# Hybrid decoder layer on eight cores: modulated x kept in DRAM, a new order of the side work, output projection between halves of the down projection, last down weights in K and V memory

**Trace summary.** The page is one execution under the profiler, slowest core; times in us unless marked ns, Lnnn a source line. Parts: engine busy times, 40 slices in busy tenths (PEclk is TensorE's granted clock), DMA queues, the critical chain, the costliest instruction groups (busy, mean ns, idle before and its releaser), DMA issues.

```text
span 2468.0 us, 34544 instructions; the slowest of 8 cores (2433.7 to 2468.0 us)
## 1 busy us (share of the span) xinstructions
PE 1519.6 (62%) x9159; PEld 723.8 (29%) x9320; DVE 1348.0 (55%) x2644; ACT 1084.3 (44%) x1557; POOL 683.1 (28%) x535
## 2 busy tenths in 40 slices
PE   1795388535766358753445677784577835963783
PEld 1343133322333223332222333331233313421331
DVE  4345255643546545654236686664778525824753
ACT  0023164422754337543544596863589701500330
POOL 2100365344533334211002222103211033304323
PEclk9785597767987569876557798996899978986897
DMA  9420453224422354213000465343122442523332
GB/s 256 77 50 22 121 124 85 74 75 114 95 58 58 103 137 101 76 58 133 3 4 9 104 127 103 99 139 122 47 70 71 120 159 87 153 77 135 108 107 85
DMA packets 125152, 231.23 MB, mean 94 GB/s; under 512 B 25299, under 2 KB 35332, under 8 KB 121894
## 3 DMA queue, kind: packets, MB, share of 16 engines
q1 hardware_dynamic: 105110, 187.72, 24.3%
q0 software_dynamic: 19280, 37.10, 9.7%
q10 hardware_dynamic: 576, 4.19, 0.6%
HBM read 233.91 MB, written 32.15 MB: 108 GB/s over the span
## 4 chain that ended last, share of the span: by engine, by line
PE 33%; DVE 24%; issue 14%; DMA 11%; POOL 9%; ACT 7%; DVEq 1%; SPq 1%; ACTq 0%; POOLq 0%
PE PP L734 28%; POOL ARENA L1867 6%; DVE ARENA L1355 5%; DVE OACC L1352 5%; DVE ARENA L1352 5%; DMA ARENA<-xt 4%; PE PP L738 4%; DVE ARENA L1349 4%; ACT ARENA L1155 2%; ACT ES L1155 2%; POOL ARENA L1925 2%; ACT WT L1155 1%; DMA KT<-w_ada 1%; DMA ARENA<-wfm 1%; DMA ARENA<-wd_s 1%
## 5 line engine op out<-in xcount | busy, mean ns | idle before, releaser
L734 PE MATMUL PP<-ARENA 128*128 128x512 bf16 (+4 forms) x4306 | 995.2, 382 | 269.2 <-POOL ARENA L1908 110.6
L1867 POOL TENSOR_TENSOR ARENA<-ARENA 128x512 f32<-128x512 f32 (+2 forms) x286 | 446.7, 1566 | 1157.4 <-ACT ARENA L1155 304.5
L734 PEld LDWEIGHTS PP<-ARENA 128*128 128x128 bf16 (+3 forms) x4408 | 422.4, 104 | 807.1 <-issue 483.3
L1155 ACT ACTIVATE ES<-PP 128x1024 f32<-128x1024 f32 (+3 forms) x320 | 285.7, 893 | 399.8 <-PE PP L738 206.5
L1155 ACT ACTIVATE WT<-PP 128x1024 bf16<-128x1024 f32 (+3 forms) x320 | 285.4, 892 | 88.8 <-PE PP L738 88.3
L1155 ACT ACTIVATE SP<-ES 128x1024 bf16<-128x1024 f32 (+3 forms) x320 | 296.7, 927 | 0.1
L1155 ACT ACTIVATE ARENA<-ARENA 128x512 f32<-128x512 f32 (+1 forms) x330 | 207.6, 629 | 155.2 <-DVE ARENA L1352 130.0
L1352 DVE TENSOR_TENSOR OACC<-OACC,FA 128x512 f32<-128x512 f32 (+3 forms) x304 | 216.2, 711 | 32.9 <-DVE FA L1349 1.7
L734 PE MATMUL PP<-QT,KT 64*128 64x512 bf16 (+3 forms) x640 | 130.1, 393 | 154.8 <-ACT WT L1155 152.8
L1352 DVE TENSOR_TENSOR OACC<-OACC,PP 128x512 f32<-128x512 f32 (+3 forms) x304 | 183.4, 603 | 31.6
L734 PE MATMUL PP<-VA,WT 128*128 128x65 bf16 x2176 | 132.4, 204 | 103.5 <-DVE OACC L1352 89.9
(11 more groups left out here) (99 smaller groups left out, 1285.5 us busy)
## 6 DMA issues: line engine op xcount, KB each, us to landing
ARENA<-wd_s SPq DMA_DIRECT2D x132, 256.0 KB, 2.9
ARENA<-xt SPq DMA_DIRECT2D x80, 256.0 KB, 2.7
ARENA<-wg_s SPq DMA_DIRECT2D x66, 256.0 KB, 2.7
ARENA<-wu_s SPq DMA_DIRECT2D x66, 256.0 KB, 2.7
ARENA<-w_ada SPq DMA_DIRECT2D x64, 256.0 KB, 2.9
ARENA<-wfm POOLq DMA_DIRECT2D x48, 256.0 KB, 5.0
ARENA<-wtm POOLq DMA_DIRECT2D x12, 1024.0 KB, 9.4
ARENA<-w_down SPq DMA_DIRECT2D x44, 256.0 KB, 3.1
```

The source lines that it names most:

```text
L734: return e.matmul(out, lhsT=lhsT, rhs=rhs, start=start, stop=stop)
L1155: return e.activation(out=out, in_=in_, func=func, bias=bias, scale=scale)
L1867: return e.tensor_tensor(out=out, in0=in0, in1=in1, op=op)
```

**Old kernel.**

- time, median of 3 runs: 2463.8 us (2458.2 to 2464.0)
- profiled execution, span of its slowest core: 2468.0 us (cores 2433.7 to 2468.0)
- mean granted TensorE clock, dies 0 and 1: 0.801, 0.793
- TensorE matmuls busy: 1519.6 us, 62%
- VectorE busy: 1348.0 us, 55%
- ScalarE busy: 1084.3 us, 44%
- GpSimd busy: 683.1 us, 28%
- DRAM read, written: 233.9 MB, 32.2 MB

**Task.**

```python
c_act = jax.nn.silu(c)
mod = c_act @ w_ada[l] + b_ada[l]
shift_a, scale_a, gate_a, shift_f, scale_f, gate_f = jnp.split(mod[:, None, :], N_MOD, axis=-1)
h = x * (1.0 + scale_a) + shift_a
y = hybrid_mixer(h, ...)      # below
x = layer_norm(DEEPNORM_ALPHA * x + (1.0 + gate_a) * y, ln1_g[l], ln1_b[l])
h = x * (1.0 + scale_f) + shift_f
y = conv_glu_ffn(h, ...)      # below
x = layer_norm(DEEPNORM_ALPHA * x + (1.0 + gate_f) * y, ln2_g[l], ln2_b[l])

def hybrid_mixer(...):
    proj = h @ w_in           # q, k, v of attention; q, k, v, gate rank 16, r of GLA
    # stick-breaking attention, per head and query block, strictly causal:
    z = q @ k.T * d ** -0.5
    log_one_minus = where(causal, log_sigmoid(-z), 0)
    tail = lax.cumsum(log_one_minus, axis=3, reverse=True) - log_one_minus
    w = where(causal, exp(log_sigmoid(z) + tail), 0)
    o_sb = head_rms_norm(w @ v) * sb_norm_g
    # gated linear attention in chunks, S_t = diag(a_t) S_{t-1} + k_t^T v_t, o_t = q_t S_t
    o_gla = head_rms_norm(gla_chunked(...)) * gla_norm_g * silu(g_r)
    return concatenate([o_sb, o_gla]) @ w_out

def conv_glu_ffn(...):
    gate, up = h @ w_ff_gate, h @ w_ff_up
    conv = sum(gp[:, i:i + S, :] * conv_w[i] for i in range(CONV_WIDTH)) + conv_b   # causal, width 3
    return (silu(conv) * up) @ w_down
```

**Patch.** Four things, with much of the order of the program around them.

- x of stages 1 to 3 is modulated ahead of its stage, one 128x512 tile at a time between other steps (`hc`), and the bf16 result is stored in DRAM (`H_S`); one transfer for each third (`load_h`) brings it into the buffer when its readers are done.
- The order of steps comes from a clock of estimated microseconds with durations for jobs, for how long a bank is held, and for pauses; each engine has an order of its own, with lags. Attention begins after two V blocks of stage 0; the steps are shared out within each stage. The 16 steps of halo attention (`hz` to `hw`) stand among the last part of the projections, ahead of the switch of the memory.
- The output projection and norm of tile t+1 (`d_rows`) stand between parts of the down projection of tile t (`f_rows`), with six row buffers `TK` for four and buffers of their own for `ONB` and `OT`. Gate, up and the first half of the down projection of tile 2 stand ahead of the end of attention.
- For tile 3 the down weights are read during gate and up into the memory that held K and V, which attention no longer needs, and its rows are done two half rows at a time.

GLA loses four vector products a pair (`KE`); their factor is applied after the state product instead.

```diff
-RATE = 1.08
-
+
+JOB_US = 2.972
+UNIT_US = 1.5
+UNIT_MIN_US = 3.662
+AHEAD = 0.03
+MG_LATE = 2
+SIDE = 0.4
...
+DVE_LAG = {
+    "srm": 6.63, "hc": 0.5, "g5": 0.0, "g12": 0.0, "g14": 0.0, "dN": 0.0, "fN": 0.5, "dS": 0.0, "fS": 0.0,
...
+PAUSE_US = {'dX': 13.0, 'hT': 12.0, 'hX': 10.0, 'fD': 1.0}
...
+FM_NAMES = ["LR", "GK0", "GK1", "GQ0", "GQ1", "Q0", "K0", "K1", "Q1", "K2", "K3", "Q2", "Q3"]
...
+NTK = 6
...
+    def order(self, lag):
+
+        late = [t + (lag.get(x[1][0], 0.0) if x[0] == "S" else 0.0) for x, t in zip(self.items, self.at)]
+        return [self.items[i] for i in sorted(range(len(late)), key=lambda i: (late[i], i))]
...
+def macro(t):
+
+    out = []
     if t == 0:
-        out.append(("cvh",))
-    for n in ("LR", "GK0", "GK1"):
-        out += [("fm", t, n, 0), ("fm", t, n, 1)]
-    for n in ("GQ0", "GQ1"):
-        out.append(("fm", t, n, 0))
+        out += [[("cv", 0)], [("cv", 1)], [("cvh",)], [("cv", 2)]]
+    for hf in range(2):
+        out += [[("fm", t, n, hf)] for n in ("LR", "GK0", "GK1")]
+    out += [[("tm", t, "GV", j)] for j in range(8)]
+    for n in ("GQ0", "GQ1", "Q0"):
+        out.append([("fm", t, n, 0)])
         if t == 0:
-            out.append(("hfm", n))
-    out += [("tm", t, "GV", j) for j in range(8)]
-    for n in ("Q0", "Q1", "Q2", "Q3"):
-        out.append(("fm", t, n, 0))
+            out.append([("hfm", n)])
+    out += [[("fm", t, "K0", 0)], [("fm", t, "K0", 1)]]
+    for j in range(4):
+        out.append([("tm", t, "R", j), ("sr", 4 * t + j), ("srm", 4 * t + j)])
+    if t == 0:
+        out.append([("hr",), ("hsr",), ("hsrm",)])
+    out += [[("fm", t, "K1", 0)], [("fm", t, "K1", 1)], [("fm", t, "Q1", 0)]]
+    if t == 0:
+        out.append([("hfm", "Q1")])
+    out += [[("fm", t, "K2", 0)], [("fm", t, "K2", 1)]]
+    for hf in range(2):
+        out += [[("tm", t, "V", 4 * hf + j)] for j in range(4)] + [[("fm", t, "K3", hf)]]
+        if t < 3:
+            out.append([("hl", t + 1, hf)])
+    for n in ("Q2", "Q3"):
...
+def d_rows(t, j):
+
+    out = [("dT", t, j), ("dT", t, j + 1)]
+    for r in (j, j + 1):
+        out += [("dO", t, r, 0), ("dO", t, r, 1), ("dS", t, r), ("dR", t, r), ("dN", t, r)]
+    return out
+
+
+def f_rows(t, gi):
+
+    out = []
+    for g in (gi, gi + 1):
+        for c in range(11):
+            out.append(("fD", t, g, c))
+            if g == 0 and t < 3 and c % 3 == 1:
+                out.append(("dW", t + 1, c // 3))
+        out.append(("fU", t, g))
+        for j in sorted({j for j, _ in FGROUPS[t][g]}):
+            if all(any((j, hf) in x for x in FGROUPS[t][:g + 1]) for hf in range(2)):
+                out += [("fS", t, j), ("fR", t, j), ("fN", t, j), ("fW", t, j)]
+    return out
...
-FGROUPS = {t: ([[(0, 0), (1, 0)], [(0, 1), (1, 1)], [(2, 0), (3, 0)], [(2, 1), (3, 1)]] if t < 2 else
-               [[(j, hf) for j in range(4) for hf in range(2)]]) for t in range(4)}
+FGROUPS = {t: ([[(0, 0), (1, 0)], [(0, 1), (1, 1)], [(2, 0), (3, 0)], [(2, 1), (3, 1)]] if t < 3 else
+               [[(j, 0), (j, 1)] for j in range(4)]) for t in range(4)}
...
-    for s in macro_head(0):
-        pl.add(s, step_weight(s), step_jobs(s))
-    gla = macro_gla(0)
-    hv = macro_heavy(0)
-    for i, s in enumerate(hv):
-        pl.add(s, step_weight(s), step_jobs(s))
-        for g in gla[i:i + 1]:
-            for s2 in g:
-                pl.add(s2, step_weight(s2), step_jobs(s2))
...
-    stream += f_groups(0)
-    for t in (1, 2, 3):
-        stream += [[s] for s in d_steps(t)]
-        stream += f_groups(t)
...
-    after_unit = {("dL", t): LAST_OF[4 * t + 3] + 4 for t in range(4)}
...
+    c0 = cut(0, ("tm", 0, "V", 1))
+    pre, rest = macros[0][:c0], macros[0][c0:]
+    macros[0] = with_ahead(0, rest)
+    for t in (1, 2):
+        macros[t] = with_ahead(t, macros[t])
+    cuts = [0] + [cut(t, ("fm", t, "K3", 1)) for t in (1, 2, 3)]
+    stages = [macros[t][cuts[t]:] + macros[t + 1][:cuts[t + 1]] for t in range(3)]
+    last = list(macros[3][cuts[3]:])
...
+    last = spread(last, [[x] for x in hs[:hs.index(("hF",))]])
+    last.append([("sw",)])
+    last += [[x] for x in [("dL", 0)] + [("dW", 0, q) for q in range(4)] + hs[hs.index(("hF",)):] + [("dK", 0, j) for j in range(4)] + d_rows(0, 0) + d_rows(0, 2)]
+    tail = []
+    for t in range(4):
+        part = [("dX", t, kc) for kc in range(8)] + e_steps(t)
+        if t == 3:
+            es = part[8:]
+            part = part[:8]
+            for i, x in enumerate(es):
+                part.append(x)
+                if i % 9 == 5 and i // 9 < 6:
+                    part.append(("wk", i // 9))
+            part += f_rows(3, 0) + f_rows(3, 2)
+            tail += part
+            break
+        part += ([("dL", t + 1)] if t < 2 else []) + [("dK", t + 1, 0), ("dK", t + 1, 1)]
+        part += f_rows(t, 0)
+        if t == 2:
+            last += [[x] for x in part]
+            tail += [("dL", 3)] + d_rows(3, 0) + [("dK", 3, 2), ("dK", 3, 3)] + d_rows(3, 2) + f_rows(2, 2)
+        else:
+            part += d_rows(t + 1, 0) + [("dK", t + 1, 2), ("dK", t + 1, 3)]
+            part += f_rows(t, 2)[:12] + d_rows(t + 1, 2) + f_rows(t, 2)[12:]
+            last += [[x] for x in part]
+    stages.append(last)
+    tail = [[x] for x in tail]
...
+    for t, groups in enumerate(stages):
+        units = [i for i, u in enumerate(UNITS) if u.t == t]
+        weights = [max(sum(step_weight(s) for s in g), 0.02) for g in groups]
+        total, used, k, x = sum(weights), 0.0, 0, (1 if t == 0 else 0)
+        while k < len(groups) or x < len(units):
+            n = units[0] + x
+            if x < len(units) and n + 3 < NU and any(s not in pl.pos for s in needs(UNITS[n + 3])):
+                side = True
+            elif k >= len(groups):
+                side = False
+            else:
+                held = any(s[0] == "dL" and n - 1 < LAST_OF[4 * s[1] + 3] + 4 for s in groups[k])
+                at_side = max([pl.now] + [pl.ready(s) for s in groups[k]])
+                at_unit = max(pl.now, pl.last_it + UNIT_MIN_US)
+                share_u, share_s = x / len(units), used / total
+                if held:
+                    side = False
+                elif x >= len(units):
+                    side = True
+                elif share_s <= share_u:
+                    side = not (at_side > pl.now + SIDE and at_unit < at_side and share_u < share_s + AHEAD)
+                else:
+                    side = at_unit > pl.now + SIDE and at_side < at_unit and share_s < share_u + AHEAD
+            if side:
+                put(groups[k])
+                used += weights[k]
+                k += 1
+            else:
+                pl.it(n)
+                x += 1
...
+ACT_ITEMS, DVE_ITEMS, POOL_ITEMS, SP_ITEMS = [PL.order(x) for x in (ACT_LAG, DVE_LAG, POOL_LAG, SP_LAG)]
...
-        GU_ISSUE.setdefault(("dX", _t, 0), []).append(("G", _i))
-        GU_ISSUE.setdefault(("dX", _t, 0), []).append(("U", _i))
+        GU_ISSUE.setdefault(("dO", _t, 3, 1), []).append(("G", _i))
+        GU_ISSUE.setdefault(("dO", _t, 3, 1), []).append(("U", _i))
...
+    H_S = nc.dram_tensor("h_s", [9, P, 8, 512], BF16).ap()
...
-    TK = [cv.take([P, D], F32) for _ in range(4)]
+    TK = [cv.take([P, D], F32) for _ in range(NTK)]
+    ONB = [cv.take([P, D], BF16) for _ in range(2)]
+    OT = [cv.take([P, 8, 128], BF16) for _ in range(2)]
...
+    WDK = KTS[:, :].rearrange("p (f n) -> p f n", n=1024)
+    WDV = VAS[:, 0:6144].rearrange("p (f n) -> p f n", n=1024)
...
     def wait_converted(e, load):
-        e.wait_ge(sm["cv_d"], 4 * (load + 1))
-        e.wait_ge(sm["cv_p"], 4 * (load + 1))
+
+        if load < 3:
+            e.wait_ge(sm["cv_d"], 4 * (load + 1))
+            e.wait_ge(sm["cv_p"], 4 * (load + 1))
+        else:
...
-                    i = e.transpose(out=bank[:, x * 128:(x + 1) * 128], in_=KE[s][:, x, :], identity=IDB)
+                    i = e.transpose(out=bank[:, x * 128:(x + 1) * 128], in_=(KI if x >= 2 else KM)[s][:, x % 2, :], identity=IDB)
...
+                    if t < 3:
+                        wd = WDR[WD_IX[(t, gi, c, hf)] % NWD][:, f2, :]
+                    else:
+                        wd = (WDK[:, fc, :] if fc < 16 else WDV[:, fc - 16, :])[:, hf * 512:(hf + 1) * 512]
+                    i = mm(PB[B[keys[x]]][:, :], ACTT[:, fc, j * 128:(j + 1) * 128], wd, fc == 0, fc == NFC - 1)
...
+        def hc(i):
+            if i % 2 == 0:
+                src, dst, kc = later_tile(e, i)
+                if i == 24:
+                    e.wait_ge(su, 36)
+                vts(dst, src, MODP[:, 8 + kc:9 + kc], MODP[:, kc:kc + 1], ALU.mult, ALU.add).then_inc(sm["cv_d"], 1)
...
-            t, r = divmod(load, 3)
-            if t > 0:
-                is_full(TM_LAST[(t - 1, "R")] if r == 2 else TM_LAST[(t - 1, "V")])
...
-                for g in range(2):
-                    vstt(KE[s][:, g, :], GKT[:, g, ca], DSV[s][:, g, 1:2], EAB[:, g, :], ALU.mult, ALU.mult).then_inc(gd, 1)
```

(102 more changed lines are left out.)

454 lines of the change are left out of this document (271 added, 183 removed), and 4 rows, old and new, of the table sem_names.

**Outcome.** Run time went down by 13.7%.

The changed kernel takes 2126.5 us (median, 2121.6 us the fastest run) against 2463.3 us for the kernel before on the same chips: ratio 0.8633, 95% interval 0.8617 to 0.8650, 337 us less. One of its four runs took 2177.7 us, with one die at a lower clock; it is left out of the ratio.

The account below looks back on a forecast made before the run. No engine was held full; holes in TensorE's work bound the kernel. From 2464 us, minus 240 behind attention, plus 90 for moved work, minus 150 from holes made 2164, stated as 2170 us, range 2070 to 2290 us.

Parts of the forecast that it names:

- No engine full, the time is in holes: Whole run: TensorE busiest, near its limit where work lies ready; time lost in holes of 31.9 to 47.4 us matmuls per 100 us.
- Behind attention, 240 us less: After attention's end near 2000 us: two whole tiles of some 220 us each shrink to about 230 us in all, 240 less.
- 90 us for tile 2's work moved under attention: Gate, up and half the down projection of tile 2 move under attention, counted there as 90 us added.
- 150 us from holes under attention: Holes of modulation, of one read-back and of the sparse stretch at 1200 us together give back about 150 us.
- Modulation, counted at 111 us, TensorE's wait for GpSimd: Between two stages: the 110.6 us wait for GpSimd's modulation of x should nearly go.
- One read-back, counted at 37 us: One of three waits for attention outputs read back from DRAM, 37 of 115 us, given back.
- The sparse stretch near 1200 us, counted at 2 us: Stretch at 1200 us with hardly any side work on offer, included without its own figure in the 150 us given back.
- The way to the other side, a finer order in which TensorE waits in turn for other engines, 2490 us: Under attention, two PSUM banks carry all side work; waits at each step stretch every stage to 2490 us; slower, chance 0.04.
- The read-back of attention's outputs, from order and shared buffer: Three waits, 115.3 us, from a buffer shared with down projection and norm, load, projection, norm in a row; should nearly go.
- The wait before the transposes, to go in part: The 64.0 us wait before the transposes is the norm itself and should go in part.
- The lower clock in the holes makes the work slower: In the holes the clock falls to between 0.53 and 0.71, so what work there is also runs slower.

**Why the prediction was right, and where it was not.**

The forecast was 2170 us, in a range of 2070 to 2290 us, with faster at 0.94; measured are 2126.5 us, ratio 0.8633 (0.8617 to 0.8650). The main cause is that TensorE stands idle less at two kinds of places: in the feed-forward part, above all at the changes from one tile to the next, and where x was modulated in one piece behind its own transfers. With both put back the kernel takes 0.9609 of the time before (0.9580 to 0.9638), 240 of the 337 us; alone they cost 124 and 90 us. Of the 124 us, 59 are the output projection behind the whole of the tile before it and 20 the place of half of tile 2 behind attention, each put back alone. The 45 us left over belong to tile 3's down weights and row groups, which were not put back alone, or to the three acting together; no run parts them.

The rest, 96 us, is everything else in the change, and it is not taken apart in full. It holds only as long as each engine has an order of its own: without the lags the kernel with both causes back is 133 us slower, 1.5% slower than the kernel before. The choice of the next step by the clock of estimated times is worth 30 us alone (0.8756, 0.8713 to 0.8799). The earlier start of attention, the buffers of their own for the read-back and the shorter sum of GLA were not put back.

**No engine full, the time is in holes.** Right. The engines' busy times stayed (TensorE 1519.6 and 1528.2 us, the first with 161 of 9320 matmul records missing); TensorE's idle time fell from 948 to 597 us.

**Behind attention, 240 us less.** Right, 244 us: from 492 to 248 us between attention's last exponential and the end. The forecast had it from about 464 to 230 us and put the difference at 240. Both ends were too short, by 28 and 18 us, so part of the fit is luck. With the old order, tile 2 behind attention and tile 3's weights streamed, it was 429 us and the kernel 124 us slower.

**90 us for tile 2's work moved under attention.** Nearly: with this work alone put back, attention's part was 99 us shorter and the part behind it 120 us longer, 20 us in all (ratio 0.8714, 0.8654 to 0.8774). About a fifth of the work vanished into idle time, and the forecast had a quarter.

**150 us from holes under attention.** Too small, and this is the term that put the forecast 44 us high. The part up to attention's last exponential lost 99 us net; with 99 us of added work that is 198 us gained, not 150. The forecast named three holes for it, of which the first two, 111 and 37 us, already make 148 us, so that the third, the sparse stretch, was counted at 2 us. What the runs show on each, and on what the sum left out (these are losses when one thing is put back, and need not add up):

- **Modulation, counted at 111 us, TensorE's wait for GpSimd.** With the tiles of x put together again, still through DRAM, the kernel was 90 us slower. The engine named in the wait was the cause only in part: GpSimd and VectorE both waited for transfers of x, 136.7 and 138.0 us, one tile after the other through two buffers. In the chain of work of one such hole, transfers of x are 35% and GpSimd's own other work, mainly on the modulation vectors, 36%. VectorE held up attention's own steps meanwhile: with the tiles together its wait for x went from 32.0 to 148.9 us, and TensorE's for `OACC`, where VectorE adds up attention's outputs, from 25.2 to 72.3 us. The DRAM copy is what lets the tiles be modulated early; that they are spread over the stage is what gives the time.
- **One read-back, counted at 37 us.** With the output projection put behind the tile before it, attention ended 62 us later, though TensorE had no wait for a read-back ahead of that end. What was gained there is the work that now runs between the parts of the down projection, and the count of the wait was too low for it.
- **The start of attention, not counted at all.** Its first exponential came at 148.0 in place of 186.9 us, 39 us earlier. How much of it is gain is open, as part of the work ahead of it only moved (112 us of matmuls lay ahead of it before, 82 us after) and no run puts it back.
- **The sparse stretch near 1200 us, counted at 2 us.** It became shorter: 89.9 us of matmuls in 200 us before, 51.6 us in 100 us after (from 1050 us). One wait of 18.4 us for a mask is gone from it. The cause is open: with the halo attention ordered behind the switch of the memory the time was the same (0.8645), but its matmuls ran at nearly the same time, from 1040 in place of 1035 us.

**The way to the other side, a finer order in which TensorE waits in turn for other engines, 2490 us.** It is real, and the engines' own orders, which the forecast did not name, kept it off. With one order for all, the kernel is 119 us slower: ScalarE waits 296.0 us in place of 186.5 for side steps of TensorE, and TensorE 277.4 us in place of 170.3 for attention's exponentials. That is 2245 us and still inside the range; 2500 us was measured with the feed-forward part and the modulation put back as well. The lags are no gain over the kernel before, which had put partner steps apart by hand: ScalarE's same waits without the one at the start are 103 us before, 109 us after and 220 us with one order. The page on TensorE of the Trainium skill (TensorE: Matmul & The Clock Gate, section on the architectural detail of the array) says that ScalarE and VectorE work off their queues strictly first in, first out. By that rule a step whose partner is late holds all behind it, and two runs agree: 119 us for the one order, and 90 us for the tiles of x put together.

**The read-back of attention's outputs, from order and shared buffer.** The wait fell as forecast (115.3 to 22.1 us), but neither cause is shown alone. The old order with the new buffers gave 7.8 us, so the order by itself does not make the wait; the shared buffer was not put back. A third thing counts that the forecast did not have, the engines' own orders: with the feed-forward part and the modulation put back the wait is 8.1 us, and 63.9 us in three pieces once all engines, and the queue that issues the transfers, follow one order. The order was worth 59 us all the same (0.8871), in the units of attention at two changes of tile, where TensorE fell to 63 and 59 us of matmuls in 100 us.

**The wait before the transposes, to go in part.** Right, and it went further than in part: from 64.0 to 13.5 us. With the old order of the feed-forward part it was 26.1 us.

**The lower clock in the holes makes the work slower.** Right for the work in the holes, and worth next to nothing in the sum, which had no term for it. The same instruction, a matmul of query and key tiles of attention, took 575 ns in the thin stretch of the kernel before, where the clock was 0.50 to 0.64 (from 1125 to 1275 us), and 387 ns in the kernel after at a clock of 1.00 (from 1500 to 1600 us). The rows give the count, then busy us and mean ns:

```profile
L734 PE MATMUL PP<-QT,KT 64*128 64x512 bf16 x22 | 6.5, 575 | 26.0 <-ACT WT L1155 26.0
```

```profile
L868 PE MATMUL PP<-QT,KT 64*128 64x512 bf16 x36 | 7.0, 387 | 0.0
```

But little work lay in the holes. The mean clock rose from about 0.80 to 0.86, yet over the whole run this matmul took 431 ns before and 433 ns after, and the most frequent one, 128x128x512, 408 and 406 ns. The Trainium skill's page TensorE: Matmul & The Clock Gate, section on HAM oscillation, describes a kernel in which the clock falls to half while TensorE waits for a transfer, so that the work behind the wait starts at the lower clock. The rows agree: the clock is 0.64 at 53.6 us of matmuls in 100 us and 1.00 at 89.3 us, and the 575 ns were measured in a stretch that begins with a wait of 18.4 us for a transfer.

**What to carry to other kernels.**

Where a wait names an engine, ask what that engine was waiting for itself: GpSimd's 110.6 us were in good part transfers of x, and the cure was to ask for them earlier and further apart. When one list orders all engines, each step that needs a partner's result wants some distance from it; give each engine its own order with a lag, for with the feed-forward part and the modulation of x put back, the finer list lost to the old one without the lags (1.0149) and won with them (0.9609). And fill the seam between two phases with the tail of the first and the head of the second, but don't count work that is moved under a busy phase at nothing: here it cost 99 us there against 120 us behind it.

**What the runs showed that was not expected.**

The losses add to more than their sum. With x modulated in one piece the kernel lost 90 us, with the old feed-forward part 124 us and with one order for all engines 119 us. The first two together cost 240 us, 26 more than their sum, which is about the width of the intervals, and all three 373 us, 40 us more than 333. That an engine that stands in one place has less slack for the next would explain it, but no run tests this.

TensorE keeps the full clock with all eight cores at work when it is fed. From 1500 to 1600 us of the kernel after, every core had 87.6 to 90.7 us of matmuls, at clocks of 0.98 to 1.00. From 2000 to 2060 us the slowest core had 60 us of matmuls in 60 us, 280 of them, at a clock of 1.00, and one core of the other die the same; the remaining six had 50.8 to 54.9 us at 0.94 to 1.00. The slowest core, in the last thin stretch and in the full one (busy us of the kernel after):

```profile
1880.00:1940.00 60.00, 29.30 (x133) 12.81 (x132) 26.86 (x42) 2.13 (x11) 19.39 (x8) 0.74 0.33 106
...
2000.00:2060.00 60.00, 60.00 (x280) 27.20 (x279) 53.56 (x83) 30.86 (x49) 21.01 (x17) 1.00 0.72 219
```
